# A hybrid decoder step on one core: the norm's end, the residual's squares, the first gathers and one stretch of products moved

## The edit

Four things are moved; no operation is added or taken out.

- The end of the retention norm (the reciprocal of the root and the last multiplication) moves from `retention` into a function `retention_end`, which VectorE runs in the first pair of `rwkv`, right behind the running sums of the decay. `r_scale` gets another place in memory, which the tile `kk` also uses.
- In the residual additions, the square and its addition to the sum go behind the next block's split.
- The first round's `gather(0)` goes ahead of the six token shifts instead of behind them.
- In the table, `kv1` gets 6.9 in place of 6.2, `kv_s5` 1.3 in place of 1.5 and `o_turned` 1.7 in place of 2.2; the sum of the table stays.

```diff
-RET_GAPS = (... ("kv_s2", 2.2), ("kv1", 6.2),
-            ("kv_s3", 0.8), ("kv_s4", 2.1), ("kv_s5", 1.5), ("o_turned", 2.2), ("summed", 1.4), ("norm", 0.6))
+RET_GAPS = (... ("kv_s2", 2.2), ("kv1", 6.9),
+            ("kv_s3", 0.8), ("kv_s4", 2.1), ("kv_s5", 1.3), ("o_turned", 1.7), ("summed", 1.4), ("norm", 0.6))
...
-        r_scale = sb("r_scale", [P, T], at=place[0])
         rk_hi = sb("rk_hi", [P, T], F32R, at=place[0])
         rk_lo = sb("rk_lo", [P, T], F32R, at=place[0] + 4 * T)
         csum = sb("csum", [P, 2, T])
+        r_scale = sb("r_scale", [P, T], at=place[0])
         kk = sb("kk", [P, T])
...
                     if r < 3:
                         dve.sem_inc(x_made, 1)
-                    squared(pr)
+
+                def take_squares(i, j):
+                    if r is None:
+                        return
+                    squared(bass.ds(i * 4 + 2 * j, 2))
                     if r == 3:
                         dve.sem_inc(x_made, 1)
                     if (i, j) == (times - 1, 1):
...
                         if j == 1 and not is_first(i):
+                            take_squares(i - 1, 1)
                             low_of(2 * i - 1)
                         if j == per // 2:
                             take(i, 0)
                         if j == per // 2 + 1:
+                            take_squares(i, 0)
                             low_of(2 * i)
...
                 take(times - 1, 1)
+                take_squares(times - 1, 1)
...
-                if h == 0:
-                    gather(0)
                 dve.wait_ge(rc_landed, h * 16 + 16)
...
                 do(dve.tensor_tensor(o_T[:, :, :], o_T[:, :, :], vg[:, 1, :, :], ALU.mult), wait=False)
-                after(ret_act, RET_ACT, "root")
+                weave("ret_norm")
+
+            def retention_end(h):
+
+                dve.wait_ge(ret_act, at(RET_ACT, "root", h))
                 do(dve.reciprocal(r_scale[:, :], r_scale[:, :]))
-                step(dve.tensor_tensor(o_ret[:, bass.ds(h * VT, VT), :], o_T[:, :, :],
-                                       r_scale[:, :].unsqueeze(1).broadcast_to([P, VT, T]), ALU.mult))
-                after(ret_dve, RET_DVE, "done")
-                weave("ret_norm")
+                dve.tensor_tensor(o_ret[:, bass.ds(h * VT, VT), :], o_T[:, :, :],
+                                  r_scale[:, :].unsqueeze(1).broadcast_to([P, VT, T]), ALU.mult).then_inc(ret_dve, 1)
+                dve.wait_ge(ret_dve, at(RET_DVE, "done", h))
...
                     after(rw_act, RW_ACT, f"gates{q}")
                     do(dve.tensor_tensor_scan(csum[:, 0, :], run_m[:, :], wa[:, 0, :], 0.0, ALU.mult, ALU.add))
                     step(dve.tensor_tensor(csum[:, 1, :], csum[:, 0, :], wa[:, 0, :], ALU.subtract))
+                    if not q:
+                        retention_end(i)
                     weave(f"rw_lora{q}")
...
+            gather(0)
             shifts_begin(0)
             for a in range(3):
                 for q in range(2):
```

More of the change, by code:

```diff
@@ L83 @@
 RW_POOL = ("lm1", "lm2", "lm4", "v_own") + tuple(f"lm{s}" for s in LEVELS[2:]) + ("u_own",)
-RET_GAPS = (("turned", 2.0), ("scores", 3.2), ("kv_s0", 0.8), ("kv_s1", 2.2), ("kv_s2", 2.2), ("kv1", 6.2),
-            ("kv_s3", 0.8), ("kv_s4", 2.1), ("kv_s5", 1.5), ("o_turned", 2.2), ("summed", 1.4), ("norm", 0.6))
+RET_GAPS = (("turned", 2.0), ("scores", 3.2), ("kv_s0", 0.8), ("kv_s1", 2.2), ("kv_s2", 2.2), ("kv1", 6.9),
+            ("kv_s3", 0.8), ("kv_s4", 2.1), ("kv_s5", 1.3), ("o_turned", 1.7), ("summed", 1.4), ("norm", 0.6))
 EACH_GAPS = (("lora", 2.8), ("kk_sum", 3.6), ("kk_root", 4.2), ("kk_exps", 1.6), ("kk_bonus", 1.5), ("turned", 1.7))
```

## The program it belongs to

```python
x = x + 0.5 * swiglu(rms_norm(x, norm_ffn1), ffn1_w_gu, ffn1_w_down)
h = rms_norm(x, norm_mix)
z = h @ w_in
o_ret = retention(...)          # 4 heads, per head: q, k 256 wide, v 512 wide, states 256 x 512
o_ret = o_ret * rsqrt(mean(o_ret * o_ret) + eps) * silu(zg)
xs = zs + (zs_prev - zs) * mu   # token shift of the RWKV columns
o_rwkv = rwkv7(...)             # 16 heads of 64, states 64 x 64
                                # decay = exp(-exp(w_log)), products of decays as running sums
merged = sigmoid(zgr) * (o_ret @ w_ret_o) + sigmoid(zgw) * (o_rwkv @ w_rwkv_o)
x = x + merged @ w_out
x = x + 0.5 * swiglu(rms_norm(x, norm_ffn2), ffn2_w_gu, ffn2_w_down)
y = rms_norm(x, norm_final)
```

## Where the time went without the edit

| what | value |
|---|---|
| median of 3 runs | 2904.41 us (2902.89 to 2906.91) |
| the profiled execution's own time | 2907.57 us |
| its span in the profile | 2905.8 us |
| TensorE matmul (PE) | busy 2878.6 us, 99% of the span, 24662 matmuls |
| VectorE (DVE) | busy 1565.2 us, 54% |
| ScalarE (ACT) | busy 1117.1 us, 38% |
| chain of work that ended last | PE 93%, DVE 3%, DMA 2%, ACT 2%, issue 1% |
| granted TensorE clock, mean | 0.995 of full speed |

### Profiler output for the unedited kernel

The page is one execution under the profiler, slowest core; times in us unless marked ns, Lnnn a source line. Parts: engine busy times, 40 slices in busy tenths (PEclk is TensorE's granted clock), DMA queues, the critical chain, the costliest instruction groups (busy, mean ns, idle before and its releaser), DMA issues.

```text
span 2905.8 us, 57236 instructions
## 1 busy us (share of the span) xinstructions
PE 2878.6 (99%) x24662; PEld 2801.4 (96%) x24662; DVE 1565.2 (54%) x1679; ACT 1117.1 (38%) x1121; POOL 107.0 (4%) x144
## 2 busy tenths in 40 slices
PE   9999999999999999999999999999999999999998
PEld 9999999999999998898999999999999999999998
DVE  6444444444567576676755655465544444444444
ACT  5333333333334353544534644333433333333333
POOL 0000000000000002011020010000000000000000
PEclk9999999999999999999999999999999999999999
DMA  5444454444556452735436544555444445444444
GB/s 209 159 166 157 160 174 167 167 165 151 165 178 232 173 191 100 255 119 208 160 121 253 173 148 161 190 200 187 164 161 162 161 160 168 174 161 171 151 160 142
DMA packets 85460, 495.80 MB, mean 171 GB/s; under 512 B 10320, under 2 KB 10496, under 8 KB 44096
## 3 DMA queue, kind: packets, MB, share of 16 engines
q1 hardware_dynamic: 71424, 444.14, 43.4%
q0 software_dynamic: 9280, 32.72, 3.2%
q10 hardware_dynamic: 4608, 16.78, 1.4%
HBM read 462.80 MB, written 30.80 MB: 170 GB/s over the span
## 4 chain that ended last, share of the span: by engine, by line
PE 93%; DVE 3%; DMA 2%; ACT 2%; issue 1%; SPq 0%; DVEq 0%; ACTq 0%; POOLq 0%
PE psum L528 29%; PE psum L529 28%; PE psum L530 28%; PE psum L876 1%; DMA out_ret_s<-sb_s_ret 1%; DVE sb_w_lo L1489 1%; PE psum L692 1%; PE psum L649 0%; DMA sb_raw<-in_gu 0%; DVE sb_w_lo L1495 0%; ACT sb_w_hi L1077 0%; PE psum L889 0%; PE psum L886 0%; PE psum L947 0%; DMA sb_s_ret<-in_s_ret 0%
## 5 line engine op out<-in xcount | busy, mean ns | idle before, releaser
L528 PE MATMUL psum<-sb_h_hi,sb_w_hi 128*128 128x288 f32 x4384 | 1314.7, 300 | 4.0 <-DVE sb_w_lo L1489 2.5
L530 PE MATMUL psum<-sb_h_hi,sb_w_lo 128*128 128x288 f32 x4384 | 1295.7, 296 | 0.0
L529 PE MATMUL psum<-sb_h_lo,sb_w_hi 128*128 128x288 f32 x4384 | 1294.9, 295 | 0.0
L1495 DVE TENSOR_TENSOR sb_w_lo<-sb_raw,sb_w_hi 128x2048 fp32r<-128x2048 f32 (+1 forms) x348 | 712.5, 2047 | 723.5 <-ACT sb_w_hi L1068 720.4
L1068 ACT ACTIVATE sb_w_hi<-sb_raw 128x2048 fp32r<-128x2048 f32 (+1 forms) x349 | 600.3, 1720 | 1245.8 <-PE psum L530 1217.1
L528 PEld LDWEIGHTS psum<-sb_h_hi,sb_w_hi 128*128 128x128 f32 x4384 | 825.0, 188 | 29.6 <-issue 20.4
L529 PEld LDWEIGHTS psum<-sb_h_lo,sb_w_hi 128*128 128x128 f32 x4384 | 825.5, 188 | 1.3 <-issue 1.0
L530 PEld LDWEIGHTS psum<-sb_h_hi,sb_w_lo 128*128 128x128 f32 x4384 | 825.4, 188 | 0.0
L529 PE MATMUL psum<-sb_g_lo,sb_w_hi 128*128 128x288 f32 x1408 | 416.7, 296 | 0.0
L528 PE MATMUL psum<-sb_g_hi,sb_w_hi 128*128 128x288 f32 x1408 | 415.6, 295 | 0.4
L530 PE MATMUL psum<-sb_g_hi,sb_w_lo 128*128 128x288 f32 x1408 | 414.6, 294 | 0.0
(11 more groups left out here) (380 smaller groups left out, 2395.1 us busy)
## 6 DMA issues: line engine op xcount, KB each, us to landing
sb_raw<-in_gu SPq DMA_DIRECT2D x175, 1024.0 KB, 4.8
sb_raw<-in_down SPq DMA_DIRECT2D x128, 704.0 KB, 4.1
sb_raw<-in_w_mix SPq DMA_DIRECT2D x72, 1024.0 KB, 4.9
sb_raw<-in_w_gates SPq DMA_DIRECT2D x32, 1024.0 KB, 5.4
sb_s_ret<-in_s_ret POOLq DMA_DIRECT2D x32, 512.0 KB, 8.0
out_ret_s<-sb_s_ret ACTq DMA_DIRECT2D x32, 512.0 KB, 5.0
sb_raw<-in_w_ro SPq DMA_DIRECT2D x16, 1024.0 KB, 4.8
sb_raw<-in_w_out SPq DMA_DIRECT2D x16, 1024.0 KB, 4.9
```

The source lines that it names most:

```text
L528: pe.matmul(out, wh, xh, start=start, stop=False)
L529: pe.matmul(out, wh, xl, start=False, stop=False)
L530: return pe.matmul(out, wl, xh, start=False, stop=stop)
L1495: dve.tensor_tensor(w_lo[:, slot, 0:cols], raw[:, slot, 0:cols], w_hi[:, slot, 0:cols].bitcast(F32), ALU.subtract).then_inc(lo_made, 2)
```

## A guess before measuring

TensorE was taken to bound the kernel, busy for 2878.6 of 2905.8 us, leaving only its few waits to win. Four terms (-2.5, -1.4, -1.0, -0.3) sum to -5.2 us, said as -4.8; predicted 2899.6 us, between 2896 and 2904.

## Measured

The edit hardly moved the run time (-0.32%).

The change makes the kernel faster: 2897.32 us (median of 13 runs) beside 2905.76 us for the kernel before on the same chip (13 runs), 8.4 us less; the ratio is 0.9968, with a 95% interval of 0.996 to 0.9976, and comes to 9.3 us less. One of the 13 runs of the kernel before was slow, at 4592.96 us, and the ratio leaves it out. Its profiled execution took 2894.88 us, with a span of 2893.1 us.

A forecast was written before the change was run, and what follows sets the result against it.

The forecast's parts named there:

- The gather ahead of the shifts: First round, before the scores: gathered keys ready some 10 us sooner, TensorE's single 2.6 us wait goes; -2.5 us.
- The longer stretch ahead of the state loads: Table: 7 more matmuls, 0.8 us more work before the state loads, shrinking two waits totalling 1.8 us to about 0.4; -1.4 us.
- The norm's end behind the decay's sums: Retention norm: split and exponentials released 2 to 3 us sooner; a third of 2.8 us of half-block split waits saved, -1.0 us.
- The squares behind the next split: Residual additions: splits come 1 to 2 us sooner but are hardly waited for; the single 1.3 us wait stays; -0.3 us.
- The way to a slower time: VectorE idles for the decay's gates, splits and key sums slip, TensorE waits about 2 us in each of four rounds: 2907.

## Review

### Why the prediction came out right in its range and low in its size

Forecast were 4.8 us less; the measured medians differ by 8.4 us (2897.32 beside 2905.76). The main cause of the outcome is that work of VectorE which TensorE didn't need yet was taken out of the way of work that TensorE was about to wait for, in three of the four parts: the squares of the residual additions went behind the next split, the norm's end behind the decay's sums, and the gathered keys came ahead of the shifts. Alone, these three took 4.0, 3.1 and 2.8 us off by the medians (2901.28, 2902.18 and 2902.53 beside 2905.31 us), and 3.6, 2.65 and 3.2 us in the stretches of the traces where they act. Which of them is largest isn't settled, since each interval is about 5 us wide. What was furthest from its forecast is the squares, with 4.0 us in place of 0.3. The forecast gave more chance (0.58) to a change within 0.2% than to the one that came (0.37), a gain of over 0.2%.

- The gather ahead of the shifts, counted as 2.5 us: alone it gave 2.8 us, so the size was right, but by luck, as two errors cancelled. The forecast had nearly all of the 2.6 us wait kept, because VectorE's work ahead of the scores stays the same. That work is just what TensorE now waits for, by 1.2 us, at the first product with the states. And the forecast had missed that the granted clock fell to 0.50 for some 3 us behind the old wait, about 1.6 us, which is saved as well. In the traces the stretch is 3.2 us shorter.
- The longer stretch ahead of the state loads, counted as 1.4 us: not borne out. Alone the new table gave 2905.12 beside 2905.31 us; the interval of the ratio (0.9991 to 1.001) would still allow 1.4 us, but the rounds of the traces don't show it. The two waits for loads (1.8 us) went, but every one of the first three rounds has about 0.7 us of fixed cost in their place, 0.4 us of it as a wait for updated states: VectorE's splits go by pieces too, and one of them moved ahead of the state updates. The forecast checked what the longer stretch would save and not what the shorter ones would expose.
- The norm's end behind the decay's sums, counted as 1.0 us, a third of the waits for splits: the mechanism was right and the size too small. It gave 3.1 us alone, with an interval of the ratio that reaches 1.0, and 2.65 us in the traces, 0.84 us a round in three rounds: three waits of 0.2 to 0.3 us went in each and one of 0.35 us came, and each stall cost some 0.2 us more than its row shows.
- The squares behind the next split, counted as 0.3 us with the words that the splits there are hardly waited for: this is the step that failed most, with 4.0 us measured and 3.6 us in the traces. I took it from the list of waits, which has no row at all for the last down products of the kernel before. But 14 times, once per inner addition of the two down stages, the split ended just after TensorE wanted it. Each stall cost about 0.3 us, and of that only some 0.02 us (0.1 at the last of a stage) lay between the records, since a matmul is recorded as 0.29 us long and the next one starts after 0.13. With the squares computed twice, the same places cost 0.8 us more each and the kernel 10.5 us more (2916.26 beside 2905.76 us), which shows that they were on the path.
- The way to a slower time was that VectorE would idle for the decay's gates and the next splits would slip. It does idle, 2.75 us in each of the first three rounds, and the split behind the moved norm's end is late. But it cost TensorE one wait of 0.35 us a round and not 2 us, since the split that used to stand behind the norm's end now runs before the idle time.

The four parts alone sum to 4.0 + 2.8 + 3.1 + 0.2 = 10.1 us by the medians and to 9.3 us by their ratios (2.9 + 3.5 + 2.9 + 0); the change measures 8.4 by the medians, and its own ratio gives 9.3. Each has an uncertainty of two to three us, so they add up as far as can be told. The two profiled executions differ by 12.7 us, more than the medians do. In the traces of before and after, 1.4 us of that is the clock, which fell in the state updates of RWKV in three rounds before and in two after. That looks like chance: it fell in 12 of the 24 such rounds (the first three of each of eight profiled kernels), from 0 to 3 times in a kernel, in no order that goes with what was changed. About 1.2 us more is the pace of the matmuls from w_out on, at the same granted clock: w_out's additions span 88.85 us in the two kernels with all three moves of VectorE's work and 89.23 us in the other six. But the same two paces show in the first FFN's first down stage too, where nothing was moved, and there they go with no change (122.17 us in five kernels, 122.7 in three). So whether the change brings the closer pace is open.

Open is whether the table makes the full change slower. Without it the kernel took 2893.05 us against 2897.32 with it, but the intervals overlap (0.9949 to 0.9969 and 0.996 to 0.9976). In the traces the rounds take 1.8 us more with the table in that pair, and 0.2 us more on the mean of all eight.

### What to carry to other kernels

Where matmuls overlap in the records, a list of waits on TensorE is a lower bound: compare the starts of the same instruction in neighbouring blocks, or the time at which the operand was done with the time at which the matmul should have come at its usual pace. On an engine that feeds TensorE in order, put first what the next block needs, and behind it what only a later sum needs. When a schedule is shared out by a table, lengthening one stretch shortens another, and the waits that the short one exposes have to be counted too.

### What the runs showed of the hardware

- A matmul that had to wait cost more than its wait: behind a stall the next one started after 0.24 us and not 0.13, at all 14 inner additions of the two down stages.
- TensorE ran the same matmuls at two paces under a granted clock of 1.00: 605 and 608 matmuls in 80 us of w_out, 122.17 and 122.68 us for the same seven additions of an FFN. What sets the pace wasn't tried.
- The granted clock fell to 0.50 behind a wait of 2.6 us in four of five profiled kernels, and it also fell with TensorE shown as busy throughout. The kernel before in its first round (us, busy time of each engine, PEclk, DMA share, GB/s):

```profile
1142.00:1143.00 1.00, 1.00 (x13) 0.77 (x12) 0.00 (x0) 0.91 (x3) 0.00 (x0) 1.00 0.20 25
1143.00:1144.00 1.00, 1.00 (x7) 0.97 (x6) 0.43 (x1) 0.71 (x1) 0.00 (x0) 0.74 0.60 123
1144.00:1146.00 2.00, 2.00 (x21) 1.64 (x20) 0.55 (x2) 0.00 (x0) 0.00 (x0) 0.50 0.98 418
...
1148.00:1150.00 2.00, 2.00 (x14) 1.72 (x12) 0.42 (x1) 2.00 (x3) 0.00 (x0) 0.50 0.00 0
1150.00:1152.00 2.00, 2.00 (x32) 1.73 (x32) 1.02 (x4) 0.40 (x1) 0.12 (x1) 0.93 0.00 0
```

In this round, 24.1 us pass between ScalarE's table load at 1142.43 and its next at 1166.51. The same stretch takes 21.2 us in the rounds without a fall, 22.6 us with a shorter one and 24.0 to 24.2 us with a longer one as here. What sets it off there wasn't tried. The clock explains in part why runs of one kernel differ: the 13 runs of the changed kernel lie between 2885.9 us (mean granted clock 0.999) and 2901.31 us (0.995).
